# Hybrid decoder trunk on one Trainium2 core: in the expert loop, VectorE computes the low half of every weight piece and GpSimd none

## Chip, cores and metric

One core of a Trainium2 chip runs the whole program as one launch. The metric is the device time of that launch in microseconds. TensorE (PE in the profile) multiplies, VectorE (DVE), ScalarE (ACT) and GpSimd (POOL) work element by element, and SyncE (SP) issues the weight DMAs.

## What is computed

The reference is a decoder trunk of two layers over 256 tokens of 1024 channels, all in float32. Each layer mixes tokens (a convolution branch and a diagonal state-space branch), attends to a memory of 256 rows, and then applies a channel mixer: a dense SwiGLU in layer 0 and eight experts in layer 1, of which each token takes two. The change touches the experts alone:

```python
def moe_swiglu(x, router_w, router_b, w_gate_up, w_down):
    t = x.reshape(bsz * s, d)                       # 256 x 1024
    logits = (t @ router_w) + router_b
    top_vals, top_idx = lax.top_k(logits, TOP_K)    # 2 of 8
    gates = ...                                     # softmax of the two, 0 elsewhere
    for e in range(N_EXPERTS):                      # 8 experts, D_FF_EXPERT = 3584
        out = out + gates[:, e:e + 1] * swiglu(t, w_gate_up[e], w_down[e])
```

`swiglu` is `(silu(g) * u) @ w_down` with `g, u = split(x @ w_gate_up)`.

## The kernel before

**Precision.** A float32 product is made of three matmuls in the rounded type fp32r. Each operand is split into a high half (its value rounded to fp32r) and a low half (what the rounding left). `three` (L723 to L731) issues high by high (L726), low by high (L727) and high by low (L728) into the same PSUM bank. So each weight has to be split before it is used: ScalarE writes the high half with a copy, and then VectorE or GpSimd subtracts it from the raw weight and writes the low half.

**Expert loop.** Every engine runs the same loop over the eight experts (`expert(it)` in each engine's block, 8 passes of a hardware loop; a second loop of 8 runs only if an expert has more than 128 tokens). An expert works on the at most 128 tokens gathered for it. Its weights come as 42 chunks of 1 MB: per block of 256 hidden columns two gate-and-up chunks (14 blocks, `gu`), and 14 chunks of the down projection (`edn`). Each chunk is 128 x 2048 numbers, and is split in two halves of 128 x 1024, so an expert has `EH` = 84 halves, numbered u. TensorE takes them in the order of `LOOP`: blocks 0 to 9 (halves 0 to 39), down piece 0 (halves 40 to 55), blocks 10 to 13 (56 to 71), down piece 1 (72 to 83). Each half feeds six matmuls of 128x128 by 128x512, so an expert has 504 of them. After every second block the activated hidden values of two blocks are transposed (`eT`, L1064, four small matmuls); the next expert's tokens are gathered by matmuls in two parts (`gather`, L1010, 16 small matmuls each, one ahead of the last `eT`, one behind down piece 1); and four matmuls (L1097, `add`) spread the result back over the 256 tokens.

**Buffers and waits.** Raw chunks land in 7 buffers (`raw_e`: three of `ring`, `memT`, `v` and two in `trigT`). The split halves have 6 slots (`half_hi`, `half_lo`, which the profile calls w_hi and w_lo). `Splitter.expert` (L629) is the step that all three engines run for half u: ScalarE waits until TensorE has finished half u-6 and the chunk has landed, then copies (L639); the engine named by `ELOW[u]` waits for that copy and subtracts (L642). TensorE waits for the low half of u (`e_low_wait`, L598) on a semaphore of the engine that made it. SyncE loads chunk c into its buffer when the second low half of chunk c-7 is done (`expert_chunk`, L671).

`ELOW` (L215) shares out the subtractions: chunks 3, 7, 11, ..., 39 of each expert go to GpSimd (20 halves) and the other 32 chunks to VectorE (64 halves):

```python
ELOW = ["pool" if u // 2 % 4 == 3 else "dve" for u in range(EH)]
```

**Order on VectorE.** Its instruction stream is in order. Ahead of each step it computes the low halves up to four beyond those that TensorE needs for that step (`ahead`, `AHEAD_H` = 4). Between them it does, per block, the product silu(g) * u (L1926); per transposed pair also the low half of the activations (L1934); and once per expert the low halves of the gathered tokens (L1875), the sum of the two down pieces (L1944), a copy (L1951), four additions to the residual (L1959), the last two of the next expert's first six halves, and four operations that build the selection matrices (`pickg` L1913, `pick` L1917).

**GpSimd** does nothing in the expert loop but its 20 subtractions. Ahead of the loop it waits for the overflow count (`over_ready`) and loads it, for the test of the second loop. Behind the loop it computes the final normalisation's factors (`h_rms`).

Of the kernel before, what the change touches and what calls it, by code (L numbers as in the profile page):

```python
# [27 lines left out]
P = 128  # L28
T = 256
# [17 lines left out]
NE = 8  # L47
# [161 lines left out]
EH = len(ECHUNKS)  # L209
EC = EH // 2  # L210
HSLOTS = 2 * SPLITS
AHEAD_H = 4
assert EC % RAW_E == 0 and EH % HSLOTS == 0

ELOW = ["pool" if u // 2 % 4 == 3 else "dve" for u in range(EH)]  # L215
SPLIT_AT = [n for n, ch in enumerate(CHUNKS) if ch[1]]
LOW_COUNT = {}
for _who in ("dve", "pool"):
# [2 lines left out]
LOW_TOTAL = {who: sum(1 for n in SPLIT_AT if CHUNKS[n][2] == who) for who in ("dve", "pool")}  # L221
ELOW_PER = {who: ELOW.count(who) for who in ("dve", "pool")}
ELOW_COUNT = [ELOW[:u + 1].count(ELOW[u]) for u in range(EH)]

# [18 lines left out]
def trunk_kernel(nc, a, out):  # L243
    with ExitStack() as ctx:
        def sb(name, shape, dt=F32):
            return ctx.enter_context(nc.sbuf_tensor(name, shape, dt))

        def sem(name):
            return ctx.enter_context(nc.semaphore(name))
# [107 lines left out]
        over = sb("over", [P, 1], I32)  # L357
# [101 lines left out]
        over_ready = sem("over_ready")  # L459
# [95 lines left out]
        def source(src, e=None):  # L555

            def tiles(w):
                return w.rearrange("(k p) n -> p k n", p=P)

            kind = src[0]  # L560
            if kind == "a":
                _, name, l, n0, c = src
                return 4, [(0, tiles(a[name][l])[:, 4 * c:4 * c + 4, n0:n0 + BLK])]
            if kind == "c":
                _, name, l, n0 = src
                return 8, [(0, tiles(a[name][l])[:, :, n0:n0 + 256])]
            if kind in ("fgu", "egu"):
                _, b, c = src
                w, f = (a["ffn_w_gate_up"][0], FF) if kind == "fgu" else (a["moe_w_gate_up"][0, e], FE)
                return 4, [(256 * g, tiles(w)[:, 4 * c:4 * c + 4, g * f + 256 * b:g * f + 256 * b + 256])  # L570
                           for g in range(2)]
            c = src[1]
            w = a["ffn_w_down"][0] if kind == "fdn" else a["moe_w_down"][0, e]
            return 2, [(0, tiles(w)[:, 2 * c:2 * c + 2, :])]
# [23 lines left out]
        def e_low_wait(eng, it, u):  # L598
            who = ELOW[u % EH]
            n = LOW_TOTAL[who] + ELOW_COUNT[u % EH] - (ELOW_PER[who] if u < 0 else 0)  # L600
            eng.wait_ge(low_done[who], it * ELOW_PER[who] + n)

        class Splitter:
# [25 lines left out]
            def expert(self, it, u):  # L629
# [5 lines left out]
                if self.who == "hi":  # L635
# [3 lines left out]
                    self.eng.activation(hi, src, ACT.Copy).then_inc(hi_done, 1)  # L639
                elif ELOW[u] == self.who:  # L640
                    self.eng.wait_ge(hi_done, i2 * EH + (len(SPLIT_AT) + u + 1))
# [1341 lines left out]
        def _(pool):  # L1983
# [35 lines left out]
            split = Splitter(GP, "pool")  # L2019
# [20 lines left out]
            def h_rms():  # L2040
                for t in range(TT):
                    note(ssq_ready, 3 if t == 0 else 1)
                    link(GP.tensor_tensor(rstd[:, t:t + 1], ssq[:, t, 0:1], ssq[:, t, 1:2], ALU.add))
                    link(GP.tensor_scalar(rstd[:, t:t + 1], rstd[:, t:t + 1], 1.0 / D, RMS_EPS, ALU.mult, ALU.add))
                    GP.tensor_tensor(rstd[:, t:t + 1], rstd[:, t:t + 1], neg_half[:, 0:1], ALU.pow).then_inc(rstd_ready, 1)
# [69 lines left out]
            for t in range(TT):  # L2115
                GP.tensor_tensor(hn[:, t, :], hn[:, t, :], fgain, ALU.mult).then_inc(gained_ready, 1)

            def expert(it):
                for u in range(HSLOTS, EH + HSLOTS):
                    split.expert(it, u)  # L2120

            split.first_experts()
            pool.wait_ge(over_ready, 1)
            most = pool.value_load(over[0:1, 0:1], min_val=0, max_val=T)
            with pool.Fori(0, NE) as e:
                expert(e)
            with pool.If(most > P):
                with pool.Fori(0, NE) as e:
                    expert(e + NE)
            h_rms()  # L2130


# [22 lines left out]
```

## Time and profile before

| | us |
|---|---|
| median of 3 runs | 2105.66 |
| lowest and highest of them | 2104.1, 2106.63 |
| profiled execution, first to last instruction (its span) | 2103.4 |
| PE busy, share of span | 1858.9, 88% |
| DVE busy | 1699.1, 81% |
| ACT busy | 1117.0, 53% |
| POOL busy | 963.2, 46% |

For the profiled execution the profile gives the span only; the device time holds a little more at either end, and the median stands 2.3 us above the span. All rows are of this one execution. Times in rows are from the start of the span. Busy time of TensorE is modelled: its matmuls overlap, so that a 128x512 matmul is shown as about 390 ns although the next one starts about 0.23 us after it. Row names: `arena` is the scratch area that holds the activations, selection matrices and the partial result.

### The profile page before, as it was taken

What the parts mean: (1) busy time and instruction counts of PE and PEld (TensorE: products, weight loads), DVE (VectorE), ACT (ScalarE), POOL (GpSimd) and SP (SyncE); (2) the same over time, 40 slices, a digit from 0 to 9 for tenths busy, and PEclk for the clock granted to TensorE, in tenths of its full rate; (3) what the DMA queues carried; (4) which work ended last, traced back from release to release, by engine and by line L of the source; (5) the groups of instructions that cost most, each with busy time, mean ns of one, the idle gap of its engine ahead of it and who ended that gap; (6) DMA issues with size and microseconds to landing.
All of it is one profiled execution on the core that took longest, in us unless ns stands there. A gap on an engine that the chain in (4) does not pass through costs nothing.

```text
span 2103.4 us, 27579 instructions
## 1 busy us (share of the span) xinstructions
PE 1858.9 (88%) x8555; PEld 1487.6 (71%) x8555; DVE 1699.1 (81%) x1830; ACT 1117.0 (53%) x1334; POOL 963.2 (46%) x838
## 2 busy tenths in 40 slices
PE   6768778999988887898999999999999999899996
PEld 6546557788876565687777777777777777677774
DVE  6799983455566998734898999989999899899997
ACT  4212234344342223343676776767767677677674
POOL 4855543299202545342443553534435345344442
PEclk9888889999999888998999999999999999999999
DMA  7223343346543323445798999999989999899994
GB/s 214 81 82 98 101 141 123 126 161 199 182 140 120 100 81 120 131 150 160 252 360 293 337 336 295 356 323 314 362 268 357 337 299 361 276 353 338 295 363 149
DMA packets 355167, 480.42 MB, mean 228 GB/s; under 512 B 11628, under 2 KB 295684, under 8 KB 355092
## 3 DMA queue, kind: packets, MB, share of 16 engines
q1 hardware_dynamic: 353536, 476.10, 67.5%
q0 software_dynamic: 736, 2.13, 0.4%
q10 hardware_dynamic: 820, 1.26, 0.2%
q8 instruction: 38, 0.62, 0.1%
q14 instruction: 37, 0.30, 0.0%
HBM read 478.40 MB, written 1.05 MB: 228 GB/s over the span
## 4 chain that ended last, share of the span: by engine, by line
DVE 38%; PE 33%; issue 18%; POOL 6%; ACT 3%; DVEq 1%; DMA 1%; ACTq 0%; POOLq 0%; SPq 0%
DVE w_lo L642 18%; PE ps L726 9%; PE ps L727 8%; PE ps L728 8%; DVE arena L498 3%; DVE w_lo L621 2%; DVE arena L1926 2%; DVE a_lo L1934 1%; DVE arena L1629 1%; PE ps L729 1%; PE ps L730 1%; PE ps L731 1%; POOL w_lo L621 1%; DVE h L1959 1%; DVE arena L1913 1%
## 5 line engine op out<-in xcount | busy, mean ns | idle before, releaser
L726 PE MATMUL ps<-w_hi,x_hi 128*128 128x512 f32 x1264 | 521.0, 412 | 106.3 <-DVE w_lo L621 43.5
L727 PE MATMUL ps<-w_lo,x_hi 128*128 128x512 f32 x1264 | 504.2, 399 | 0.0
L728 PE MATMUL ps<-w_hi,x_lo 128*128 128x512 f32 x1264 | 504.2, 399 | 0.0
L726 PEld LDWEIGHTS ps<-w_hi,x_hi 128*128 128x128 f32 x1264 | 245.5, 194 | 182.8 <-DVE w_lo L621 46.8
L642 DVE TENSOR_TENSOR w_lo<-ring,w_hi 128x1024 fp32r<-128x1024 f32 x230 | 332.7, 1500 | 11.1 <-DVE a_lo L1934 5.2
L639 ACT ACTIVATE w_hi<-ring 128x1024 fp32r<-128x1024 f32 x288 | 290.4, 1054 | 40.7 <-PE ps L728 38.0
L618 ACT ACTIVATE w_hi<-ring 128x2048 fp32r<-128x2048 f32 x97 | 185.5, 1914 | 215.5 <-PE ps L728 144.2
L726 PE MATMUL ps<-w_hi,a_hi 128*128 128x512 f32 x696 | 280.9, 404 | 19.7 <-DVE w_lo L642 12.2
L642 DVE TENSOR_TENSOR w_lo<-trigT,w_hi 128x1024 fp32r<-128x1024 f32 x160 | 277.8, 1783 | 7.1 <-DVE arena L1926 3.6
L642 POOL TENSOR_TENSOR w_lo<-ring,w_hi 128x1024 fp32r<-128x1024 f32 x64 | 201.7, 3172 | 177.5 <-ACT w_hi L639 177.5
L728 PEld LDWEIGHTS ps<-w_hi,x_lo 128*128 128x128 f32 x1264 | 244.4, 193 | 53.9
L727 PEld LDWEIGHTS ps<-w_lo,x_hi 128*128 128x128 f32 x1264 | 245.9, 195 | 49.4 <-issue 1.7
L727 PE MATMUL ps<-w_lo,a_hi 128*128 128x512 f32 x696 | 275.4, 396 | 0.0
L728 PE MATMUL ps<-w_hi,a_lo 128*128 128x512 f32 x696 | 274.8, 395 | 0.0
L621 DVE TENSOR_TENSOR w_lo<-ring,w_hi 128x2048 fp32r<-128x2048 f32 x69 | 168.5, 2442 | 88.3 <-ACT w_hi L618 86.0
L621 POOL TENSOR_TENSOR w_lo<-ring,w_hi 128x2048 fp32r<-128x2048 f32 x28 | 129.6, 4630 | 169.0 <-ACT w_hi L618 168.9
L639 ACT ACTIVATE w_hi<-trigT 128x1024 fp32r<-128x1024 f32 x192 | 194.1, 1054 | 23.3 <-PE ps L728 23.3
L726 PEld LDWEIGHTS ps<-w_hi,a_hi 128*128 128x128 f32 x696 | 133.4, 192 | 59.8 <-DVE w_lo L642 22.6
L642 POOL TENSOR_TENSOR w_lo<-memT,w_hi 128x1024 fp32r<-128x1024 f32 x32 | 79.2, 2494 | 197.9 <-ACT w_hi L639 197.9
L498 DVE SCALAR_TENSOR_TENSOR arena<-arena,taps 128x256 f32<-128x256 f32 x180 | 160.4, 933 | 3.3 <-DVE arena L1610 3.3
L642 POOL TENSOR_TENSOR w_lo<-v,w_hi 128x1024 fp32r<-128x1024 f32 x32 | 95.4, 3003 | 144.0 <-ACT w_hi L639 144.0
L728 PEld LDWEIGHTS ps<-w_hi,a_lo 128*128 128x128 f32 x696 | 133.2, 191 | 28.9
(276 smaller groups left out, 2957.0 us busy)
## 6 DMA issues: line engine op xcount, KB each, us to landing
ring<-in_moe_w_gate_up SPq DMA_DIRECT2D x214, 512.0 KB
trigT<-in_moe_w_gate_up SPq DMA_DIRECT2D x112, 512.0 KB
trigT<-in_moe_w_down SPq DMA_DIRECT2D x40, 1024.0 KB
ring<-in_moe_w_down SPq DMA_DIRECT2D x40, 1024.0 KB
memT<-in_moe_w_gate_up SPq DMA_DIRECT2D x64, 512.0 KB
v<-in_moe_w_gate_up SPq DMA_DIRECT2D x64, 512.0 KB
ring<-in_w_in SPq DMA_DIRECT2D x28, 1024.0 KB
ring<-in_ffn_w_gate_up SPq DMA_DIRECT2D x44, 512.0 KB
```

Of the source, the lines that this page charges most:

```text
L498: return E.scalar_tensor_tensor(conv[:, c, :], src, w, conv[:, c, :], ALU.mult, ALU.add)
L618: self.eng.activation(w_hi[:, m % SPLITS, :], ring[:, n % RAW, :], ACT.Copy).then_inc(hi_done, 1)
L621: self.eng.tensor_tensor(w_lo[:, m % SPLITS, :], ring[:, n % RAW, :], w_hi[:, m % SPLITS, :].bitcast(F32), ALU.subtract).then_inc(low_done ...
L639: self.eng.activation(hi, src, ACT.Copy).then_inc(hi_done, 1)
L642: self.eng.tensor_tensor(lo, src, hi.bitcast(F32), ALU.subtract).then_inc(low_done[self.who], 1)
L726: pe.matmul(o, hi, w_h, start=start, stop=False)
L727: pe.matmul(o, hi, w_l, start=False, stop=False)
L728: return pe.matmul(o, lo, w_h, start=False, stop=stop)
L729: pe.matmul(o, w_h, hi, start=start, stop=False)
L730: pe.matmul(o, w_h, lo, start=False, stop=False)
L731: return pe.matmul(o, w_l, hi, start=False, stop=stop)
L1926: V.tensor_tensor(h1[:, b % 4, :], sil[:, b % 4, :], o[:, 256:512], ALU.mult).then_inc(h1_ready, 1)
```

## The change

`ELOW` names VectorE for all 84 halves, and GpSimd's block loses its expert loops, with the six first halves (of which it had none), the wait for `over_ready` and the load of the count. Every wait on low halves is derived from `ELOW` (`ELOW_PER`, `ELOW_COUNT`), so TensorE and SyncE now wait on VectorE's semaphore in all cases. Nothing else differs; in particular ScalarE's copies, the six slots, the seven raw buffers and the orders of work stay.

```diff
-ELOW = ["pool" if u // 2 % 4 == 3 else "dve" for u in range(EH)]
+ELOW = ["dve"] * EH
...
                 GP.tensor_tensor(hn[:, t, :], hn[:, t, :], fgain, ALU.mult).then_inc(gained_ready, 1)
 
-            def expert(it):
-                for u in range(HSLOTS, EH + HSLOTS):
-                    split.expert(it, u)
-
-            split.first_experts()
-            pool.wait_ge(over_ready, 1)
-            most = pool.value_load(over[0:1, 0:1], min_val=0, max_val=T)
-            with pool.Fori(0, NE) as e:
-                expert(e)
-            with pool.If(most > P):
-                with pool.Fori(0, NE) as e:
-                    expert(e + NE)
             h_rms()
```

## Rows read from the trace of the kernel before

**Rows 1.** The page's first line.

```profile
span 2103.4 us, 27579 instructions
```

**Rows 2.** TensorE's loop branch, L1099: one per expert, first and last start.

```profile
L1099 PEldq FUSED_REGOPS  x8: 50/50/50, 1004.8 to 1949.6; - x8
L1099 PEldq ALU_OP  x8: 32/32/32, 1138.0 to 2084.4; - x8
```

**Rows 3.** Busy time in the third expert: all engines, TensorE's clock, DMA share, GB/s.

```profile
1274.70:1409.65 134.95, 127.69 (x575) 102.04 (x574) 124.15 (x99) 96.56 (x111) 59.78 (x20) 1.00 0.96 326
```

**Rows 4.** The same expert, low halves alone (L642): DVE, POOL, clock, DMA share, GB/s.

```profile
1274.70:1409.65 134.95, 103.73 (x64) 59.78 (x20) 1.00 0.96 326
```

**Rows 5.** Waits from 1000 to 2080 us: total us, times, longest.

```profile
PEld ps L726 <- DVE w_lo L642: 67.3, 71, 2.1
```

**Rows 6.** Instructions of line L642: duration ns minimum/median/maximum.

```profile
L642 DVE TENSOR_TENSOR w_lo<-ring,w_hi x230: 1208/1215/3435, 989.7 to 2090.3; 128x1024 fp32r<-128x1024 f32 x115
```

**Rows 7.** VectorE in order of time, start of the fourth expert: start, duration, line.

```profile
1412.29 0.69 DVE L1959 TENSOR_TENSOR h<-h,ps 128x512 f32<-128x512 f32 x1 [0.22 <-PE ps L1097]
1413.19 2.36 DVE L642 TENSOR_TENSOR w_lo<-ring,w_hi 128x1024 fp32r<-128x1024 f32 x2 [0.22 <-DVE h L1959]
1415.47 0.34 DVE L1913 TENSOR_SCALAR arena<-arena 128x128 f32<-128x128 f32 x1
1416.01 2.48 DVE L1913 TENSOR_SCALAR arena<-arena 128x128 f32<-128x128 f32 x1 [0.19 <-DVE arena L1913]
1418.78 2.08 DVE L1917 TENSOR_SCALAR arena<-arena 128x128 f32<-128x128 f32 x1 [0.30 <-DVE arena L1913]
...
1421.63 0.42 DVE L1926 TENSOR_TENSOR arena<-arena,ps 128x256 f32<-128x256 f32 x1 [0.24 <-DVE arena L1917]
...
1424.56 2.35 DVE L642 TENSOR_TENSOR w_lo<-trigT,w_hi 128x1024 fp32r<-128x1024 f32 x2
1426.84 0.41 DVE L1926 TENSOR_TENSOR arena<-arena,ps 128x256 f32<-128x256 f32 x1
1427.47 6.12 DVE L642 TENSOR_TENSOR w_lo<-trigT,w_hi 128x1024 fp32r<-128x1024 f32 x2 [0.22 <-DVE arena L1926]
```

**Rows 8.** GpSimd in order of time, the same stretch.

```profile
1416.00 4.77 POOL L642 TENSOR_TENSOR w_lo<-memT,w_hi 128x1024 fp32r<-128x1024 f32 x2 [18.27 <-ACT w_hi L639]
1426.48 6.03 POOL L642 TENSOR_TENSOR w_lo<-ring,w_hi 128x1024 fp32r<-128x1024 f32 x2 [5.71 <-ACT w_hi L639]
```

**Rows 9.** VectorE in order of time, at a transposed pair of the third expert.

```profile
1366.91 0.42 DVE L1926 TENSOR_TENSOR arena<-arena,ps 128x256 f32<-128x256 f32 x1 [1.30 <-ACT arena L1353]
...
1368.55 3.90 DVE L642 TENSOR_TENSOR w_lo<-v,w_hi 128x1024 fp32r<-128x1024 f32 x2 [0.22 <-ACT w_hi L639]
```

**Rows 10.** TensorE in order of time, third expert, at a transpose and without waits.

```profile
1308.10 0.60 PE L1064 MATMUL ps<-ident,arena 128*128 128x128 f32 x4
1308.45 0.47 PE L726 MATMUL ps<-w_hi,x_hi 128*128 128x512 f32 x1
...
1349.66 0.39 PE L726 MATMUL ps<-w_hi,a_hi 128*128 128x512 f32 x1
...
1355.78 0.39 PE L726 MATMUL ps<-w_hi,a_hi 128*128 128x512 f32 x1
```

**Rows 11.** TensorE in order of time, end of the third expert.

```profile
1387.00 0.66 PE L1064 MATMUL ps<-ident,arena 128*128 128x128 f32 x4 [0.92 <-DVE arena L1926]
...
1405.19 1.95 PE L1010 MATMUL ps<-arena,hn 128*128 128x128 f32 x16
1408.40 3.70 PE L1097 MATMUL ps<-arena 128*128 128x512 f32 x8 [1.26 <-DVE arena L1944]
1411.54 0.80 PE L726 MATMUL ps<-w_hi,x_hi 128*128 128x512 f32 x1
```

**Rows 12.** Two stretches of 10 us, columns as in rows 3.

```profile
1355.00:1365.00 10.00, 9.99 (x45) 7.94 (x44) 10.00 (x7) 7.41 (x10) 3.84 (x2) 1.00 1.10 348
...
1370.00:1380.00 10.00, 9.72 (x46) 7.74 (x44) 9.78 (x8) 7.60 (x11) 4.53 (x3) 1.00 1.03 410
```

## Prediction

> **What bounds the kernel now.** First the size of the stretch that the change touches. TensorE's loop branch marks the experts [rows 2]: the loop starts at 1004.8, the first expert ends at 1138.0 (133.2 us), and seven more end at 2084.4, so each of those takes (2084.4 - 1138.0) / 7 = 135.2 us. The loop is 1079.6 of the 2103.4 us span [rows 1, 2]; everything ahead of it and the 19 us behind it do not change.
>
> Then the busy times within one expert [rows 3]: of 134.95 us TensorE is busy 127.7, VectorE 124.2, ScalarE 96.6, GpSimd 59.8, and the DMA engines move 326 GB/s. TensorE and VectorE are both near full, so busy shares don't tell which one leads. The waits do [rows 5]: TensorE's weight loads wait for low halves made by VectorE, 67.3 us in 71 waits, or 8.4 us per expert, and no wait for one of GpSimd's stands above the small ones. VectorE is late, and TensorE waits for it.
>
> Why VectorE is late is in the durations. A low half takes it 1208 ns at least and 1215 ns in the median, but 3435 at most [rows 6]. Its order of time beside GpSimd's [rows 7, 8] shows when: the two halves at 1424.56 take 2.28 us until the next instruction, 1.14 each; the two at 1427.47 take 6.12, and GpSimd is then busy from 1426.48 to 1432.51. The same holds for the tiny selection operations: 0.34 us at 1415.47, then 2.48 and 2.08 while GpSimd subtracts from 1416.00 to 1420.77. So VectorE pays for GpSimd's help. Operations that read PSUM (L1926, 0.41 us) don't stretch.
>
> The Trainium skill says of this, in "SBUF — State Buffer", section "Who interferes with whom", that a VectorE instruction with two SBUF inputs and a GpSimd one that reads SBUF exclude each other for the whole instruction. By that rule alone all of GpSimd's 59.8 us per expert would be lost to VectorE; the trace shows about half of it (below), and the trace is used.
>
> **The change part by part.** All per expert, other than the first, and against the profiled execution.
>
> 1. *Stretching removed.* VectorE's 64 low halves take 103.7 us [rows 4]; at the undisturbed step of 1.137 us (2.28 / 2, rounded [rows 7]) they would take 72.8. So 30.9 us go. The two stretched selection operations give back 2.48 + 2.08 - 2 x 0.345 = 3.9 us. Together 34.8.
> 2. *Work added.* 20 halves at 1.137 us: 22.7 us more. Net, VectorE's busy time falls by 12.1, from 124.2 to 112.
> 3. *VectorE's own length.* With the gaps between its linked steps: 84 x 1.137 = 95.5; a block's product takes 0.63 (1426.84 to 1427.47 [rows 7]), with the low activations of a pair 1.64 (1366.91 to 1368.55 [rows 9]), so 7 x 0.63 + 7 x 1.64 = 15.9; four residual additions, and five other operations of the same width priced like them, at 0.90 (1412.29 to 1413.19 [rows 7]), 8.1; the selection matrices 1421.63 - 1415.47 - 3.9 = 2.3. Sum 121.8 us. The same count for before (add 34.8, take off 22.7) gives 133.9 of the 135.2: VectorE is the bound now, and that cap falls to 121.8.
> 4. *TensorE's length, which comes next.* 27 steps from 1349.66 to 1355.78 give 0.2267 us a matmul [rows 10]; 504 of them 114.2. Seven transposes at 0.35 [rows 10], 2.5, with about 0.1 late for the matmul behind each, 0.6. Two gathers at about 1.8 (the 1.95 of the row less the overlap of the last), 3.6, and the small transpose of the selection matrix 0.2. The four additions 1408.40 to 1411.54, 3.1, and 0.4 for the slow first matmul behind them [rows 11]. Sum 124.6. Two waits at the expert's end are VectorE's too: 0.92 us at 1387.00 for the last product, and 1.26 at 1408.40 for the sum of the down pieces [rows 11]. In both places VectorE was still on low halves that it owed. I keep 0.2 of the second, as those two steps follow each other with little cover by the gather; the first goes. With some 0.7 for what I can't see, 125.5 us.
> 5. *Is the order kind enough?* The tightest place is the expert's start, where VectorE has the additions and selections to do and halves 6 and 7 are now its own. It is free at 1413.19, does halves 4 and 5 until 1415.47, the selections until 1417.8, and half 6 until 1419.0. TensorE, which starts block 0 at 1411.54 with 0.4 us lost and takes 6 x 0.2267 = 1.36 us a half, wants half 6 at 1420.1: 1.1 us to spare. From then on two blocks cost VectorE 8 x 1.137 + 0.63 + 1.64 = 11.37 us and TensorE 48 x 0.2267 + 0.44 = 11.32. That is level, so the margin stays near 0.8 to 1.0 us over blocks 0 to 9. In down piece 0 VectorE needs 18.2 us for 16 halves and TensorE 21.8, and the margin becomes the full four halves ahead.
> 6. *Queues.* SyncE waits for the same low halves under one semaphore. A raw buffer is freed by VectorE where it was freed by GpSimd, 6 us for a pair, so not later. ScalarE does the same work, 96.6 of 125.5 us. GpSimd's wait for the overflow count, its load and its loops are removed; its next work, behind the loop, waits for ScalarE's sums as before. These are priced at nothing: what covers them is the whole loop.
> 7. *DMA.* An expert's weights are 326 GB/s x 134.95 us = 44.0 MB. In full stretches the engines move 348 GB/s of gate-and-up rows and 410 of down rows [rows 12]; two thirds and one third of the bytes take 84.3 + 35.8 = 120.1 us. The cover shrinks from 15 us to 5, but seven buffers even it out. The Trainium skill gives about 358 GB/s as a core's share in "HBM Reference", section "Specifications (TRN2)"; by that figure the estimate is 123.0 us, while rows 12 show 410 in a stretch, and the trace decides.
>
> The sum: seven experts save 135.2 - 125.5 = 9.7 us each, 67.9, and the first 133.2 - 125.5 = 7.7. Together 75.6. The span becomes 2103.4 - 75.6 = 2027.8, and the time, with the 2.3 us by which the median stands above it, **2030 us**.
>
> **The rivals.**
>
> *A, TensorE becomes the bound* (the forecast, 2022 to 2040, 69%). For it: the stretched durations coincide with GpSimd's to the tenth of a microsecond, and both lengths were counted from undisturbed rows.
>
> *B, VectorE stays the bound in the gate-and-up blocks* (13%). The margin of 1 us at half 6 rests on chains that I joined, and from there the two engines are level within 0.05 us per pair of blocks. If TensorE waits some 0.4 us once per pair of blocks, and as much again where it catches up, an expert takes about 128.5, and the time is 2105.7 - 7 x 6.7 - 4.7 = 2054. Against it: VectorE's whole length is 121.8, so a wait at one place is made good at another.
>
> *C, the DMA engines become the bound* (10%). If the queue can't hold more than 348 GB/s on average, an expert takes 44.0 / 0.348 = 126.5 us, 2038 us in all; at 340 GB/s 129.5, 2062. For it: the share is 0.96 now. Against it: nothing waits for a landing in the loop, and down rows go faster. The sentence "HBM is almost always your end-to-end bottleneck" of the Trainium skill ("SBUF — State Buffer", section "A bandwidth-pool intuition that's wrong (but worth ruling out)") would make this the likeliest; the trace has ScalarE waiting for slots instead.
>
> *D, slower* (5%). The long low halves aren't GpSimd's doing but that of a neighbour that stays (the DMA writes into the same buffers, or ScalarE). Then 84 halves keep the mean of 103.73 / 64 = 1.62 us, an expert takes 84 x 1.62 + 26.3 + 3.9 = 166 us, and the time is 2105.7 + 8 x 31 = 2354. It decides from a mean of (135.2 - 30.2) / 84 = 1.25 us on. Against it: undisturbed halves stand beside full DMA traffic too.
>
> *E, nothing moves* (3%). The waits don't go but change places, or the loop doesn't do what the diff says; 2105.7.
>
> **How the numbers follow.** The time is A's. The range is 2021 to 2062: below, A with nothing of the 0.7 and 0.2 left and a little more; above, B and most of C. It leaves out D, E and the tails. A, B and C are faster by over 0.2% (about what a measurement of this kernel can tell from no change, 4 us): 0.92; E 0.03; D 0.05.
>
> **What the changed profile would show.** Low halves on VectorE at 1.21 us with none above 1.3; about 112 us of VectorE busy per expert; the selection operations all at 0.35; experts 125 to 126 us apart; TensorE's waits for low halves under 1 us per expert; the wait ahead of the additions down to 0.2; the DMA rate at 350 GB/s and no wait for a landing. Waits of TensorE for L642 at the start of each pair of blocks would mean B; waits of ScalarE for a DMA, C; low halves of 3 us with GpSimd idle, D.

## The result and the profile after

The changed kernel takes 2053.63 us (median of 3, 2052.47 to 2056.95) against 2105.66: a ratio of 0.9757, 95% interval 0.9741 to 0.9772. It is faster by 52 us. The forecast was 75.6 us faster (2030), so the direction and the main mechanism were right, and 23.6 us are missing. The time falls on the number that was worked out for rival B (2054), but, as the experiments show, not by B's mechanism.

First the experts, from TensorE's loop branch (first and last start), beside [rows 2]:

```profile
L1099 PEldq FUSED_REGOPS  x8: 50/50/50, 1002.0 to 1902.9; - x8
L1099 PEldq ALU_OP  x8: 32/32/32, 1130.3 to 2030.9; - x8
```

The seven later experts take (2030.9 - 1130.3) / 7 = 128.7 us each, where 135.2 were before and 125.5 were forecast: 3.2 us too much in each, 22.4 in all. The first takes 128.3, which is 2.8 too much; the loop also began 2.8 us sooner, which takes this back, and it does so by chance: over all kernels of this study it began between 1002.0 and 1006.5. Of the 23.6 us that are missing, the seven later experts are thus all but about one.

Busy time within two experts (columns as in [rows 3]), and the low halves alone, as in [rows 4] but without GpSimd's columns:

```profile
1258.46:1387.95 129.49, 127.18 (x575) 103.89 (x576) 113.84 (x118) 96.22 (x112) 0.00 (x0) 0.99 1.00 341
1517.39:1645.48 128.09, 126.18 (x575) 102.43 (x576) 113.64 (x118) 96.24 (x112) 0.00 (x0) 1.00 1.01 344
```

```profile
1258.46:1387.95 129.49, 97.13 (x84) 0.99 1.00 341
```

VectorE makes 84 low halves in 97.1 us where it needed 103.7 for 64, and all its work in 113.6 to 113.8 us (forecast 112) where it needed 124.2. The durations at L642 in the loop, beside [rows 6]:

```profile
L642 DVE TENSOR_TENSOR w_lo<-trigT,w_hi x192: 1216/1219/1227, 1017.8 to 2023.5; 128x1024 fp32r<-128x1024 f32 x192
```

No half in the loop is stretched, from whichever buffer; the longest one of the launch, 3.0 us, is at 987.3, ahead of the loop. The waits from 1000 to 2040 us, beside [rows 5]:

```profile
DVE arena L1913 <- issue: 18.5, 7, 3.1
PEld ps L726 <- DVE w_lo L642: 19.0, 18, 2.5
```

TensorE's weight loads wait 19.0 us for low halves, not 67.3, and its matmuls wait once in each of the seven later experts, for half 6, by 1.3 to 2.1 us. But there is a new line: VectorE stands idle ahead of L1913, once in each of the seven later experts, for 2.3 to 3.1 us and 18.5 us in all, "issue" meaning that nothing in the profile releases it. The expert's start shows it, in VectorE's order of time beside [rows 7]:

```profile
1392.82 2.36 DVE L642 TENSOR_TENSOR w_lo<-ring,w_hi 128x1024 fp32r<-128x1024 f32 x2 [0.22 <-DVE h L1959]
1397.97 0.35 DVE L1913 TENSOR_SCALAR arena<-arena 128x128 f32<-128x128 f32 x1 [2.79 <-issue]
...
1400.27 2.36 DVE L642 TENSOR_TENSOR w_lo<-memT,w_hi 128x1024 fp32r<-128x1024 f32 x2 [0.24 <-DVE arena L1917]
```

and TensorE's:

```profile
1399.35 0.39 PE L728 MATMUL ps<-w_hi,x_lo 128*128 128x512 f32 x1
1401.55 0.50 PE L726 MATMUL ps<-w_hi,x_hi 128*128 128x512 f32 x1 [1.81 <-DVE w_lo L642]
```

The selection operations, which took 6.16 us, now take 1400.27 - 1397.97 = 2.30 as forecast. But the first of them comes 2.8 us late, half 6 (at 1400.27) with it, and the margin of 1.1 us that the forecast found there turns into a wait of 1.8. L1913 is the first operation behind the loop's turn, the jump from the end of the loop's body back to its start.

What could hold VectorE there? The page of the profile counts the instruction transfers (DMA transfers that bring program code) of the whole launch. First the kernel before, then the changed one:

```profile
q14 instruction: 37, 0.30, 0.0%
```

```profile
q14 instruction: 72, 0.59, 0.1%
```

35 transfers of 8 KB more. Their records lie in the loop, five in each of the seven later experts, two of them right behind VectorE's turn; the kernel before has none between 1104.7, in its first expert, and 2046.0, in its last. In the expert shown above, VectorE's branch stands at 1393.38, the two transfers start at 1394.73 and 1395.07, and the first operation behind the branch starts at 1397.97. From one of VectorE's loop branches (L1967) to the next there were 252 instructions and there are 292: a wait and a subtraction for each of 20 halves.

The wait has a second cost in some experts. Over the stretch from 1272 to 1276 the granted clock is 0.57 (columns as in [rows 3]):

```profile
1272.00:1276.00 4.00, 3.92 (x10) 3.14 (x11) 3.78 (x6) 0.32 (x1) 0.00 (x0) 0.57 0.35 108
```

TensorE ran at 1.2 GHz instead of 2.4 for some 3.4 of these 4 us (0.57 is 0.5 for 86% of them), behind a wait of 1.83 us for half 6, and its matmuls came 0.43 us apart instead of 0.23. Two of the seven later experts show this, and they are the longest: 129.4 and 129.5 us against 128.1 to 128.8 for those without.

### The profile page after: what moved, and what is told of

Its sections match the earlier page's. It is cut to its first block, busy times and chain, and to the rows that moved or that the text cites. A ratio compares the mean times of both kernels' runs of the same rounds, so it can differ in the third digit from the quotient of the medians.

```text
span 2050.7 us, 27558 instructions
## 1 busy us (share of the span) xinstructions
PE 1850.9 (90%) x8555; PEld 1496.2 (73%) x8555; DVE 1615.0 (79%) x1990; ACT 1114.9 (54%) x1334; POOL 480.5 (23%) x678
## 3 DMA queue, kind: packets, MB, share of 16 engines
q10 hardware_dynamic: 820, 1.26, 0.2%
## 4 chain that ended last, share of the span: by engine, by line
PE 54%; DVE 25%; issue 10%; POOL 6%; ACT 3%; DMA 1%; DVEq 1%; ACTq 0%; POOLq 0%; SPq 0%
PE ps L726 15%; PE ps L728 15%; PE ps L727 15%; DVE w_lo L642 8%; DVE arena L498 3%; DVE w_lo L621 2%; PE ps L729 1%; PE ps L730 1%; PE ps L731 1%; DVE arena L1629 1%; DVE h L1959 1%; PE ps L1010 1%; POOL w_lo L621 1%; DVE arena L1699 1%; DVE arena L1610 1%
## 5 line engine op out<-in xcount | busy, mean ns | idle before, releaser
L642 DVE TENSOR_TENSOR w_lo<-ring,w_hi 128x1024 fp32r<-128x1024 f32 x294 | 344.9, 1226 | 30.0 <-ACT w_hi L639 18.1
L642 DVE TENSOR_TENSOR w_lo<-trigT,w_hi 128x1024 fp32r<-128x1024 f32 x192 | 224.3, 1220 | 10.1 <-DVE arena L1926 4.8
L727 PEld LDWEIGHTS ps<-w_lo,a_hi 128*128 128x128 f32 x696 | 133.1, 191 | 27.2
L1166 ACT ACTIVATE arena<-ps 128x512 f32<-128x512 f32 x40 | 23.8, 596 | 177.5 <-PE ps L728 141.2
```

The lines of the kernel that those rows point to most:

```text
L642: self.eng.tensor_tensor(lo, src, hi.bitcast(F32), ALU.subtract).then_inc(low_done[self.who], 1)
L727: pe.matmul(o, hi, w_l, start=False, stop=False)
L1166: nc.scalar.activation(dst, o[:, 0:512], func, scale=scale).then_inc(sema, 1)
```

## The experiments

Two theories of the missing 23 us stood: **F**, instruction fetches at the loop's turn, since VectorE's loop body no longer stays whole in the memory that it runs from (its instruction buffer), and **B** or **O**, the order and quantity of VectorE's work. All kernels are edits of the changed kernel or of the one before. Ratios are against the kernel before on the same chip, which took 2105.8 to 2106.1 us there.

### e3_gpsimd_beside: is it GpSimd's work that stretches VectorE's?

```diff
+            with pool.Fori(0, NE) as e:
+                for u in range(HSLOTS, EH):
+                    if u // 2 % 4 == 3:
+                        pool.wait_ge(hi_done, e * EH + (len(SPLIT_AT) + u + 1))
+                        GP.tensor_tensor(fgain, fgain, fg, ALU.subtract).then_inc(pool_step, 1)
...
```

> The changed kernel, with GpSimd put back to work at the same 20 places per expert, each paced by the same copy of ScalarE: it subtracts two 128x1024 tiles that nothing else uses (a gain that is done with less the final gain). Nothing waits for it, and VectorE still makes all 84 low halves. Theory C (GpSimd's reads stretch VectorE's): low halves up to 3.4 us return, VectorE loses some 31 to 35 us per expert again, its own length becomes 121.8 + 34.8 = 157 us, and the time rises by about 8 x 28 to 2280 us. Rival N (in the kernel before it was waiting for GpSimd's results, or sharing the raw buffers, that cost): the low halves stay at 1.22 us and the time at 2053.

Measured: 2277.76 us, ratio 1.0821 (1.0803 to 1.0839), and (2255.6 - 1157.9) / 7 = 156.8 us per later expert. Nothing waits for GpSimd here and it touches none of the weight buffers, yet low halves on VectorE are stretched while it works. VectorE and GpSimd in order of time:

```profile
1345.22 4.63 DVE L642 TENSOR_TENSOR w_lo<-ring,w_hi 128x1024 fp32r<-128x1024 f32 x4 [0.22 <-DVE a_lo L1934]
...
1350.40 5.33 DVE L642 TENSOR_TENSOR w_lo<-memT,w_hi 128x1024 fp32r<-128x1024 f32 x2 [0.22 <-DVE arena L1926]
1355.65 2.35 DVE L642 TENSOR_TENSOR w_lo<-v,w_hi 128x1024 fp32r<-128x1024 f32 x2
```

```profile
1349.34 2.37 POOL L2123 TENSOR_TENSOR arena<-arena 128x1024 f32<-128x1024 f32 x1 [9.04 <-ACT w_hi L639]
1351.87 2.78 POOL L2123 TENSOR_TENSOR arena<-arena 128x1024 f32<-128x1024 f32 x1 [0.16 <-POOL arena L2123]
```

Two halves take 5.33 us where GpSimd works and 2.35 just behind. One expert (columns as in [rows 3]):

```profile
1633.94:1790.92 156.98, 135.33 (x575) 105.14 (x574) 142.75 (x119) 98.28 (x112) 59.26 (x20) 0.97 0.84 281
```

N falls, and that GpSimd's work stretches VectorE's is shown. The size is less well met than the time: 59.3 us of GpSimd's work lengthen VectorE's busy time by 142.75 - 113.8 = 29 us, not by 34.8, and this kernel, too, has a gap of 2.0 to 2.4 us behind the loop's turn, which theory C's number (2280) leaves out. That the number is met to 2 us is partly luck.

### e4_leave_out: TensorE's own pace

```diff
-ELOW = ["dve"] * EH
+ELOW = ["none" if u // 2 % 4 == 3 else "dve" for u in range(EH)]
...
             who = ELOW[u % EH]
+            if who == "none":
+                eng.wait_ge(hi_done, it * EH + (len(SPLIT_AT) + u + 1))
+                return
```

> The changed kernel, but the 20 low halves that were GpSimd's are computed by nobody: TensorE and SyncE wait for the high half instead, and TensorE multiplies what the slot held. VectorE's loop body is 252 instructions again and its own length 121.8 - 22.7 = 99 us. It shows TensorE's own pace: the forecast said 124.6 to 125.5 us per expert. Theory F: no gap, no repeated instruction transfers, an expert of 126.4 us (what the changed kernel's experts come to without the wait at half 6 and the slow clock behind it), time about 2034. If TensorE's floor is as forecast, 125.5 and 2027. Rival C2 (the DMA engines bound it): 128 or more, with waits of ScalarE for landings.

Measured: 2024.91 us, ratio 0.9619 (0.9603 to 0.9635). One expert, columns as in [rows 3]:

```profile
1254.56:1379.30 124.74, 124.74 (x576) 102.65 (x575) 92.81 (x98) 96.17 (x111) 0.00 (x0) 1.00 1.03 353
```

In the later experts TensorE never waits for a low half, and an expert takes 124.8 us: the forecast's sum for TensorE was 124.6. Both times expected, 2034 and 2027, were too long, as both still held waits of TensorE. The DMA engines deliver 353 GB/s and nothing waits for a landing, so rival C is out: its floor lies below 124.8. This kernel left two things out at once, the 20 halves of work and the 40 instructions, so it doesn't tell F from B.

### e1_merge_down, e2_before_long_loop: the body made shorter, and longer

e1 makes the low halves of a down chunk in one operation:

```diff
+                elif ECHUNKS[u][0][0] == "edn":
+                    if k == 1:
+                        self.eng.wait_ge(hi_done, i2 * EH + (len(SPLIT_AT) + u + 1))
+                        s = (u % HSLOTS) // 2
+                        self.eng.tensor_tensor(w_lo[:, s, :], raw_e[c % RAW_E], w_hi[:, s, :].bitcast(F32),
+                                               ALU.subtract).then_inc(low_done[self.who], 2)
```

> The changed kernel, but in the down pieces VectorE computes the low half of a whole chunk (128x2048) with one wait and one subtraction instead of two of each. It does the same computation; VectorE's loop body shrinks from 292 to 264 instructions (before the change it had 252). Theory F (the 2.8 us in which VectorE issues nothing at each expert's start are instruction fetches, since the loop body has outgrown what stays in the instruction buffer; the trace of the changed kernel shows four or five 8 KB instruction transfers per expert on queue 14 where the kernel before had none): if 264 fits, the gap before L1913 goes from 2.8 to 0, the repeated transfers vanish, TensorE's 2 us wait at half 6 goes, and an expert takes 126.4 instead of 128.7 us: about 2053.6 - 7 x 2.3 - 2 = 2035 us. Rival O (the gap comes from the order of waits at the loop's turn, or from the branch itself): the gap stays at 2.8 us and the time stays at 2053. Rival G (granularity: one low half of 2.3 us comes too late for TensorE in the down pieces): gap gone but new waits of about 1 us in the down pieces.

Measured: 2040.75 us, ratio 0.9691 (0.9674 to 0.9707), 126.8 us per expert (2035 and 126.4 were expected). The gap ahead of the selection operations is gone, and so are the repeated transfers:

```profile
q14 instruction: 36, 0.29, 0.0%
```

Part of rival G was true too: TensorE's matmuls wait 0.9 us at the start of down piece 0. The body came to 278 instructions, not 264, as an increment by two took an instruction of its own.

e2 was meant to lengthen the body of the kernel before to 292, with two satisfied waits at each of GpSimd's places:

```diff
+                elif self.who == "dve":
+                    for _ in range(2):
+                        self.eng.wait_ge(late_loaded, 64)
```

> The kernel before, with GpSimd's 20 low halves per expert kept, and two waits that are always satisfied put into VectorE's stream at each of these 20 places, so that its loop body has 292 instructions as in the changed kernel. Theory F: repeated instruction transfers appear once per expert and a gap of about 2.8 us stands before L1913; VectorE is the bound here, so the expert grows by up to 2.8 us plus the 40 waits' own issue time if that shows (135.2 to about 138, time 2105.7 + 8 x 2.8 = 2128). Rival O (not the length of the body): no gap, no transfers, 2106 within 0.3%.

Measured: 2106.84 us, ratio 1.0007 (0.9998 to 1.0017). Only one wait of each two was left in the program: 272 instructions, 37 transfers, no gap. As a test of 292 it is inconclusive; it shows that 20 more waits cost no more than 0.2 us an expert (135.4 against 135.2).

### e5_before_292 and e6_merge_292: 292 instructions with the old work, and with e1's

Both add increments of unused semaphores to the loop, which nothing waits for: in e5 two where e2 had waits, in e6 one for each down chunk of e1.

```diff
+                elif self.who == "dve":
+                    for i in range(2):
+                        self.eng.sem_inc(pad[i], 1)
```

> The second form of e2, whose doubled waits had been folded into one (its loop body came to 272 instructions, without any repeated transfer): the kernel before with two increments of unused semaphores at GpSimd's 20 places in VectorE's stream, so that the loop body is 292 instructions as in the changed kernel, while the work of every engine is that of before. Theory F (length): four or five instruction transfers per expert on queue 14 and a gap of 2.4 to 2.8 us before L1913; VectorE is the bound in this kernel, so an expert grows from 135.2 by 2 to 3 us and the time to 2121 to 2130. Rival O (what matters is the order of the changed kernel's work): no transfers, no gap, 2106.

Measured: 2116.72 us, ratio 1.0055 (1.0039 to 1.0072). The transfers are back (73 in the launch), and with them the gap:

```profile
1280.55 2.36 DVE L643 TENSOR_TENSOR w_lo<-ring,w_hi 128x1024 fp32r<-128x1024 f32 x2 [0.22 <-DVE h L1963]
1285.78 2.44 DVE L1917 TENSOR_SCALAR arena<-arena 128x128 f32<-128x128 f32 x1 [2.87 <-issue]
1288.42 0.35 DVE L1917 TENSOR_SCALAR arena<-arena 128x128 f32<-128x128 f32 x1 [0.19 <-DVE arena L1917]
```

O falls as the cause of the gap: the kernel before, with all its work unchanged, gets the gap from the length alone. The loss, 1.0 to 1.6 us per expert, is smaller than was expected (2 to 3): 2.9 us late, the selection operations meet GpSimd's subtractions once instead of twice (one of 2.44 us where [rows 7] have 2.48 and 2.08), so about two of the 2.9 us come back.

> e1 (whose body came to 278 instructions, ran without repeated transfers and took 2040.8 us) with one increment of an unused semaphore where each of the 14 first halves of the down chunks had its instructions, so that the body is 292 again; all work as in e1. Theory F: the gap of 2.8 us and the transfers return, TensorE waits about 2 us at half 6 of each expert, an expert takes 128.7 us instead of 126.8, and the time is 2040.8 + 8 x 1.9 = 2056. Rival M (e1 gained because merged low halves save VectorE time and waits, not because of the body's length): stays at 2041.

Measured: 2062.34 us, ratio 0.9793 (0.9777 to 0.9810): 21.6 us more than e1 for 14 increments that do nothing. 72 transfers, a gap again, 129.7 us per expert. Expected were 128.7 and 2056; I had sized the effect at 1.9 us an expert and it is 2.9, which is also what the kernels below show for the changed kernel. M falls.

### e7_loop_moved, e9_moved_48, e10_moved_16, e11_merge_moved_16: length or place?

The increments now stand ahead of the loop, so that the loop of the changed kernel (e7, e9, e10) or of e1 (e11) is as it was, but lies later in VectorE's stream. e7 puts 100 right ahead of the loop; the others put theirs near the launch's start, where VectorE waits 10.8 us:

```diff
             V.memset(half_pi[:, :], math.pi / 2)
+            for i in range(48):
+                V.sem_inc(pad[i % 2], 1)
```

> The changed kernel with 100 increments of unused semaphores ahead of VectorE's expert loop, so that the loop of 292 instructions starts 100 instructions later in the stream. If only the length of the body decides, gap and transfers are as in the changed kernel and the time is 2053 to 2056. If what decides is how the body lies against the 8 KB (128-instruction) pieces in which the transfers come, the number of transfers per expert changes, and the gap may shrink or vanish: then 2035 to 2040.

Measured: 2041.00 us, ratio 0.9692 (0.9676 to 0.9709). 38 transfers in the launch, no gap in any later expert, and 125.7 us per expert. So the place decides, together with the length. The 100 increments themselves hold VectorE 9.6 us ahead of the first expert. The three kernels that follow test one rule: the body stays in the buffer as long as it touches no more than two pieces of 256 instructions. Where the loop starts within a piece was fitted to the earlier runs, 221 to 234 instructions into it, since from there 278 instructions touch two pieces and 292 touch three.

> The changed kernel with 48 increments of unused semaphores in VectorE's stream near the launch's start, where VectorE waits 10.8 us for its first factor, so that they cost nothing there. Theory P (the body is kept as long as it touches at most two pieces of 256 instructions; from the lengths 278 that fitted and 292 that did not at the same start, the loop starts 221 to 234 instructions into such a piece): moved by 48 it starts 13 to 26 into the next one, 292 instructions touch two pieces, no repeated transfers, an expert of 125.7 us as in e7 and 2041 less e7's 9 us ahead of the loop: 2030 to 2033 us. Rival Q (e7's result came from its pause ahead of the loop, or a shift of 48 is not enough): transfers and gap stay, 2053.

> The same with 16 increments. Theory P: the loop starts 237 to 250 into a piece of 256, its 292 instructions still touch three pieces, so transfers and gap of 2.8 us stay: 2053 us. Rival S (any shift, or the mere presence of the increments, cures it): 2031 us.

> e1 (278 instructions, 2040.8 us, no repeated transfers) moved by the same 16 increments. Theory P: its start moves from 221 to 234 to 237 to 250 into a piece; 278 instructions from there touch three pieces, so the transfers and the gap appear in a body that was short enough before: an expert of 129.4 us as in e6 and a time of 2062 us. Rival L (only the length decides, with a limit between 278 and 292): nothing changes, 2041 us.

| kernel | body | moved by | instruction transfers in the launch | us per expert | us |
|---|---|---|---|---|---|
| changed kernel | 292 | 0 | 72 | 128.7 | 2053.6 |
| e10_moved_16 | 292 | 16 | 72 | 128.6 | 2053.7 |
| e9_moved_48 | 292 | 48 | 37 | 125.7 | 2034.2 |
| e7_loop_moved | 292 | 100 | 38 | 125.7 | 2041.0 |
| e1_merge_down | 278 | 0 | 36 | 126.8 | 2040.8 |
| e11_merge_moved_16 | 278 | 16 | 72 | 129.7 | 2061.0 |

All came out as the rule had it, e9 with 2034.2 us where 2030 to 2033 were expected. e10 rules out that the increments as such help, and e11 that a limit between 278 and 292 would explain it: the short body fails too, once it is moved by 16. e9 took 0.9657 (0.9643 to 0.9670), e10 0.9751 (0.9735 to 0.9767) and e11 0.9792 (0.9777 to 0.9808) of the kernel before. In e9 the turn of the loop reads, beside the two lines of the changed kernel above:

```profile
1264.35 2.36 DVE L643 TENSOR_TENSOR w_lo<-ring,w_hi 128x1024 fp32r<-128x1024 f32 x2 [0.22 <-DVE h L1962]
1266.63 0.34 DVE L1916 TENSOR_SCALAR arena<-arena 128x128 f32<-128x128 f32 x1
```

What these runs can't tell is why a body that doesn't fit costs about 2.6 us at its turn and nothing seen at the other pieces that it fetches; presumably those are fetched ahead. The Trainium skill says as much, in "Runtime: NRT & Kernel Launch", section "Instruction fetch mechanics": the instruction memory of most engines holds 32 KiB or 512 instructions, as two blocks of 256, is filled in order, and "a taken branch whose target isn't in the current 2-page window forces a DMA fetch". The rule above is this one. The runs agree with the stall at the branch, and add its size: 1.9 to 3.1 us over all kernels that have it, 2.3 to 3.1 in the changed kernel.

They don't single out the 256 and the two. By the Trainium skill's figures one of the 8 KB transfers would be 128 instructions (an estimate), and a rule of at most three pieces of 128 sorts all kernels here just as well: it also lets 278 fit and 292 not, makes both fail when moved by 16, and lets 292 fit when moved by 48 or 100. What is shown without any rule is that the same body has the gap or not by its place.

### e8_merge_best: e1 without its wait

e1 with the first down chunk still in halves, and one count per merged operation:

```diff
+MERGED = set(DOWN[2:])
+    ELOW_COUNT.append((ELOW_COUNT[-1] if u else 0) + (0 if u in MERGED and u % 2 else 1))
...
+                elif u in MERGED:
...
```

> The best version that the results point to: e1, but the first chunk of down piece 0 is still split in two halves (in e1 TensorE waited 1.0 us there, since the merged low half came after the gate-and-up blocks that had used up the margin), and a merged subtraction counts once, so that it needs no second increment: a body of some 266 instructions. Both theories of its gain expect no gap and no repeated transfers. The wait of 1.0 us at that place should go: an expert of 125.8 us and 2040.8 - 8 = 2033 us. If the wait moves to the next chunk instead, it stays at 2040.

Measured: 2036.82 us, ratio 0.9672 (0.9656 to 0.9688), 126.3 us per expert with 266 instructions. Splitting the first chunk moved the wait to the next one, which is merged, and shrank it from 0.9 us to 0.3, so a part of the gain came; 2033 us and 125.8 were expected. e9, which computes as the changed kernel does and only moves its loop, is the fastest of the complete kernels: 2034.2 us, 19 below the changed kernel and 72 below the one before.

## Why the prediction was right, and where it missed

1. *Stretching removed, work added* (steps 1 to 3): right in kind, and near in size. Durations fell to 1.22 us, VectorE's busy time to 113.8 us per expert where 112 were worked out, so the net gain was 10.4 us and not 12.1; e3 put GpSimd's load back on top and lengthened VectorE's work by 29 us, where this price was 34.8.
2. *TensorE's length* (step 4): 124.6 worked out, 124.8 measured in e4, where TensorE waits for no low half. The 125.5 forecast for the whole chain was right for a loop without fetches: 125.7 in e7 and e9. Of the two waits at the expert's end, the one for the last product fell from 0.92 to 0.24 where it was to vanish, and the one ahead of the additions from 1.26 to 0.23 (0.2 was kept), in this row of the changed kernel:

```profile
1387.84 3.70 PE L1097 MATMUL ps<-arena 128*128 128x512 f32 x8 [0.23 <-DVE arena L1944]
```

3. *Is the order kind enough* (step 5): this is the step that failed. It took VectorE from the second of its two low halves straight to the selection operations, as in [rows 7]. They came 2.8 us later in the changed kernel, and half 6 with them; the margin of 1.1 us was sized well, and became a wait of 1.8. The order is kind enough: in e9 and e7, the same order without the gap, TensorE doesn't wait there.
4. *What was left out of the count*: steps 5 and 6 counted the engine time of the added instructions and not their number. With 40 more in the loop body, at this place in the stream, every turn waits for code. By the difference to e9's experts this costs 128.7 - 125.7 = 3.0 us in each of the seven later ones, 21 us of the miss of 23.6: the wait of 1.3 to 2.1 us at half 6, the slow clock in two of them, and smaller waits further on, as VectorE runs with less margin. The times of the two kernels lie 19.4 us apart, as e9's loop happened to begin 2.7 us later.

   The first expert has no turn ahead of it, and its 2.8 us too much go with the clock. Its mean granted clock was 0.98, against 1.00 in the kernel before: 3.4 us from 1006.3 on were at 1.2 GHz. The same body of 278 took 128.1 us for its first expert at 0.98 (e1) and 125.7 at 1.00 (e11). The forecast had put nothing for the clock there.
5. *Queues and DMA* (steps 6 and 7): right. no cost of SyncE or ScalarE shows, and at 344 GB/s, or 353 in e4, no landing was waited for.
6. *Rivals*: A's mechanism holds, but its range (2022 to 2040) doesn't hold the changed kernel's time. B gave 2054, and the agreement is a coincidence: B had TensorE wait about 0.4 us at each pair of blocks, while the trace has one wait of 1.8 us at half 6, due to something that B doesn't name. C is excluded by e4, D by the low halves of 1.22 us in the changed kernel and by e3, E by the result.

## What to carry to other kernels

Before giving an engine "help" from another, look at the longest durations of its instructions, not at the mean: an operation that is at times 3.4 us instead of 1.2 may have a neighbour, and here VectorE was busy for 10.4 us less per expert after it had taken 20 helped operations back. Count a loop body's instructions as well as their time: for the bodies of 278 and 292 here, the place in the stream decided whether every turn paid about 2 to 3 us, and 48 idle instructions far ahead of the loop cured it. And when a time agrees with a rival's number, check the rival's place in the trace before believing it.

## What the runs showed of the hardware

- The fetch at a loop's turn depends on the place of the loop: 16 instructions ahead of it took a body of 278 from no repeated transfer to 36 more in the launch (e1, e11), and 48 ahead of it freed one of 292 (e9).
- In two of the changed kernel's seven later experts, a wait of 1.8 us of an otherwise full TensorE was followed by 3.4 us at 1.2 GHz; waits of 1.3 to 2.1 us in the five others were not, the longest of all, 2.1 us, among them. What decides between them stays open.
- 59.3 us of GpSimd's work beside VectorE's lengthened VectorE's by 29 us, though it touched none of the weight buffers (e3).
- Two equal satisfied waits in a row leave one instruction in the program (e2), and an increment by two takes an instruction of its own (e1).
